# Six blocks of the second mixer's output product moved ahead, and the scores' maximum moved ahead of the gate

### What does this kernel compute?

```python
def hybrid_mixer(x, mix_norm, w_in, conv_w, conv_b, dt_bias, a_log, d_skip, ssd_norm, rel_bias, w_out):
    h = rms_norm(x, mix_norm)
    proj = h @ w_in
    ...  # z, xbc, dt, q, k, v are slices of proj
    y = ssd_chunked(xs, dt, a, bmat, cmat, d_skip).reshape(bsz, seqlen, SSD_INNER)
    y = rms_norm(y * jax.nn.silu(z), ssd_norm)
    att = chunked_rel_attention(q, k, v, rel_bias)
    return jnp.concatenate([y, att], axis=-1) @ w_out

def second_block(x, ...):
    x = x + 0.5 * swiglu(rms_norm(x, ffn1_norm), ffn1_w_gate, ffn1_w_up, ffn1_w_down)
    x = x + hybrid_mixer(x, mix_norm, w_in, ...)
    x = x + 0.5 * swiglu(rms_norm(x, ffn2_norm), ffn2_w_gate, ffn2_w_up, ffn2_w_down)
    return rms_norm(x, final_norm)
```

### What does the change do?

On TensorE the output product becomes a function over a list of (row, block) pairs. The first six of the list, blocks 0 to 2 of rows 0 and 1, are issued in the last pair behind the last state-space product and ahead of the token sums; the other ninety come where the whole product stood, row 0 from block 3, row 1 from block 3, then rows 2 to 7. The rows' banks go 1, 3, 0, 2 instead of 0, 1, 2, 3, and the first gate product of the feed-forward waits for a later residual row, since its bank is now row 6's. On VectorE the maximum of the second head stands ahead of gate 0 in every pair; in the three looped pairs normalise stands ahead of gate 1 too. The weights are laid out on the host in the list's order.

```diff
--- before.py
+++ after.py
@@ -77,6 +77,14 @@
 ADA_HEAD = 4 * P
 
 
+
+
+
+OUT2_EARLY = 6
+OUT2 = [(_m, _k) for _k in range(3) for _m in range(2)]
+OUT2 = sorted(OUT2) + [(0, _k) for _k in range(3, 12)] + [(1, _k) for _k in range(3, 12)]
+OUT2 += [(_m, _k) for _m in range(2, KD) for _k in range(12)]
+OUT2_BANK = [1, 3, 0, 2]
 SPLIT_BEFORE = {U_HEAD: 0}
 for _from, _to, _n in ((U_HEAD, U_OUT1, 7 * HEADS), (U_OUT1, U_UP1, 8), (U_UP1, U_DN1, 2 * NJ1),
                        (U_DN1, U_UPA, 24), (U_UPA, U_DNA, 2 * NJ2), (U_DNA, U_BC, 24), (U_BC, U_PAIR, 5),
@@ -714,7 +722,7 @@
                     project(bank[2 * (j % 2) + 1][:, :], u_up, 2 * j + 1, i, 4)
 
                 if n == 4:
-                    pe.wait_ge(res_done, 8 * 4 + KD - 3)
+                    pe.wait_ge(res_done, 8 * 4 + KD - 1)
                 gate(0, ready=ready)
                 if n == 4:
                     pe.wait_ge(res_done, 8 * 4 + KD)
@@ -774,6 +782,28 @@
             project(bank[4][:, :], U_PAIR, 2)
             pe.wait_ge(r["g_evac"], 6)
             pe.wait_ge(r["tr_evac"], 2)
+
+            def out2(first, end):
+                for b in range(first, end):
+                    m, k = OUT2[b]
+                    if b % BLOCKS == 0:
+                        split_wait(U_OUT2, b // BLOCKS)
+                    if m >= 4 and k == 0:
+                        pe.wait_ge(res_done, 8 * 4 + m - 3)
+                    if k < 4:
+                        pe.wait_ge(r["o_low"], k + 2)
+                    else:
+                        low_wait(40, k - 4)
+                    xh, xl = (tile_of(MH, k), tile_of(ML, k)) if k < 4 else (tile_of(YH, k - 4), states_low(k - 4))
+                    wh, wl = (part(W, U_OUT2, b // BLOCKS, b % BLOCKS) for W in (WH, WL))
+                    to = bank[OUT2_BANK[m % 4]][:, :]
+                    mm(to, wl, xh, start=(k == 0), stop=False)
+                    mm(to, wh, xh, start=False, stop=False)
+                    last = mm(to, wh, xl, start=False, stop=(k == 11))
+                    if b % BLOCKS == BLOCKS - 1:
+                        last.then_inc(unit_done, 1)
+                    elif k == 11:
+                        last.then_inc(r["yms"], 1)
 
             def pair(t, is_last):
 
@@ -873,6 +903,8 @@
                 pe.wait_ge(r["y_skip"], 2 * t + 3)
                 heads_y(1, 2)
                 if is_last:
+                    pe.wait_ge(r["z_silu"], 8)
+                    out2(0, OUT2_EARLY)
                     pe.wait_ge(r["yss_done"], 8)
                     token_sums(4).then_inc(r["yms"], 1)
                     turn(1)
@@ -891,28 +923,7 @@
             pair(3, True)
 
 
-            for m in range(KD):
-                if m == 1:
-                    pe.wait_ge(r["z_silu"], 8)
-                if m >= 4:
-                    pe.wait_ge(res_done, 8 * 4 + m - 3)
-                for k in range(12):
-                    b = m * 12 + k
-                    if b % BLOCKS == 0:
-                        split_wait(U_OUT2, b // BLOCKS)
-                    if k < 4:
-                        pe.wait_ge(r["o_low"], k + 2)
-                    else:
-                        low_wait(40, k - 4)
-                    xh, xl = (tile_of(MH, k), tile_of(ML, k)) if k < 4 else (tile_of(YH, k - 4), states_low(k - 4))
-                    wh, wl = (part(W, U_OUT2, b // BLOCKS, b % BLOCKS) for W in (WH, WL))
-                    mm(bank[m % 4][:, :], wl, xh, start=(k == 0), stop=False)
-                    mm(bank[m % 4][:, :], wh, xh, start=False, stop=False)
-                    last = mm(bank[m % 4][:, :], wh, xl, start=False, stop=(k == 11))
-                    if b % BLOCKS == BLOCKS - 1:
-                        last.then_inc(unit_done, 1)
-                    elif k == 11:
-                        last.then_inc(r["yms"], 1)
+            out2(OUT2_EARLY, len(OUT2))
             silu_up(4, U_UPB, NJ2, NJ1 + NJ2, 48)
             ffn_down(U_DNB, NJ2, NJ1 + NJ2, 5)
             sum_squares(5)
@@ -1621,11 +1632,15 @@
                     select(0, 1, t + 1)
                 times_g(1, 0)
                 times_g(1, 1)
+                biased_max(1)
                 gate(0)
-                biased_max(1)
                 skip(1)
-                gate(1)
-                normalise(1)
+                if is_last:
+                    gate(1)
+                    normalise(1)
+                else:
+                    normalise(1)
+                    gate(1)
                 def ssd_norm(tiles):
                     for k in tiles:
                         STT(tile_of(MIX, k), tile_of(MIX, k), v("ssd_norm_2", k), bank[4][:, :], ALU.mult, ALU.mult).then_inc(r["ynorm"], 1)
@@ -1655,7 +1670,7 @@
                 else:
                     dve.wait_ge(r["yms"], m // 2 + 2)
                 x = tile_of(XT, m)
-                STT(x, bank[m % 4][:, :], one[:, :], x, ALU.mult, ALU.add).then_inc(res_done, 1)
+                STT(x, bank[OUT2_BANK[m % 4]][:, :], one[:, :], x, ALU.mult, ALU.add).then_inc(res_done, 1)
                 dve.wait_ge(res_done, 8 * 4 + m + 1)
                 low_of_x(m, 48, "ffn2_norm_2")
                 if m % 4 == 3:
@@ -1738,7 +1753,8 @@
         parts += [xbc[t:t + 1], z[t:t + 1], qkv[t:t + 1], qkv[4 + t:5 + t], xbc[4 + t:5 + t],
                   qkv[8 + t:9 + t], z[4 + t:5 + t], b]
     w_out = _blocks(w["w_out_2"]).reshape(KD, 12, P, P)
-    parts.append(_units(np.concatenate([w_out[:, KD:], w_out[:, :KD]], 1).reshape(-1, P, P)))
+    w_out = np.concatenate([w_out[:, KD:], w_out[:, :KD]], 1)
+    parts.append(_units(np.stack([w_out[m, k] for m, k in OUT2])))
     parts += ffn2(2)
     stream = np.concatenate(parts)
     assert stream.shape == (N_UNITS, P, UNIT), stream.shape
```

### What did one profiled run look like?

The page is one execution under the profiler, slowest core; times in us unless marked ns, Lnnn a source line. Parts: engine busy times, 40 slices in busy tenths (PEclk is TensorE's granted clock), DMA queues, the critical chain, the costliest instruction groups (busy, mean ns, idle before and its releaser), DMA issues.

```text
span 2022.8 us, 25020 instructions
## 1 busy us (share of the span) xinstructions
PE 1943.0 (96%) x8654; PEld 1559.7 (77%) x8654; DVE 972.6 (48%) x1099; ACT 837.1 (41%) x1072; POOL 791.6 (39%) x353
## 2 busy tenths in 40 slices
PE   2999999998999999999999999999998999999998
PEld 1777777776788888888888888777676788888886
DVE  6666666666534333223344331447786634344323
ACT  2566666663455554223232222355555323232221
POOL 4222222224344444444444444432222344444443
PEclk9999999999899999999999999899999999999999
DMA  6233333331222222222222233222111222222321
GB/s 274 103 126 124 124 123 126 124 125 69 75 94 97 95 94 102 94 102 85 99 98 93 95 104 107 79 84 73 67 68 54 73 93 94 97 100 93 104 104 73
DMA packets 54324, 202.59 MB, mean 100 GB/s; under 512 B 6032, under 2 KB 6160, under 8 KB 53392
## 3 DMA queue, kind: packets, MB, share of 16 engines
q1 hardware_dynamic: 54288, 202.10, 28.3%
HBM read 199.98 MB, written 2.10 MB: 100 GB/s over the span
## 4 chain that ended last, share of the span: by engine, by line
PE 90%; DVE 5%; issue 1%; ACT 1%; POOL 1%; DMA 1%; DVEq 0%; SPq 0%; ACTq 0%; POOLq 0%
PE bank L543 26%; PE bank L548 26%; PE bank L544 26%; PE bank L909 1%; PE bank L910 1%; PE bank L911 1%; PE bank L654 1%; PE bank L628 1%; PE bank L663 1%; POOL SS L448 1%; DVE MIX L1571 1%; DVE SQ L1573 1%; DMA XT<-in_xt 1%; PE bank L814 1%; DVE MIX L1246 1%
## 5 line engine op out<-in xcount | busy, mean ns | idle before, releaser
L456 POOL TENSOR_TENSOR WL<-ring,WH 128x1024 fp32r<-128x1024 f32 x309 | 755.2, 2444 | 1164.3 <-ACT WH L934 1164.2
L543 PE MATMUL bank<-HH,WL 128*128 128x512 f32 x1864 | 744.8, 400 | 9.8 <-ACT HH L955 4.4
L544 PE MATMUL bank<-HH,WH 128*128 128x512 f32 x1864 | 731.4, 392 | 0.0
L934 ACT ACTIVATE WH<-ring 128x1024 fp32r<-128x1024 f32 x317 | 335.5, 1060 | 935.7 <-PE bank L548 865.9
L548 PE MATMUL bank<-HL,WH 128*128 128x512 f32 x1864 | 464.1, 391 | 0.9 <-DVE HL L1246 0.8
L543 PEld LDWEIGHTS bank<-HH,WL 128*128 128x128 f32 x1864 | 353.3, 190 | 92.9 <-issue 13.6
L544 PEld LDWEIGHTS bank<-HH,WH 128*128 128x128 f32 x1864 | 353.4, 190 | 76.1 <-issue 4.3
L548 PEld LDWEIGHTS bank<-HL,WH 128*128 128x128 f32 x1864 | 351.1, 188 | 76.0 <-DVE HL L1246 3.2
L544 PE MATMUL bank<-FH,WH 128*128 128x512 f32 x544 | 211.8, 389 | 0.0
L543 PE MATMUL bank<-FH,WL 128*128 128x512 f32 x544 | 211.7, 389 | 0.0
L548 PE MATMUL bank<-FL,WH 128*128 128x512 f32 x544 | 135.0, 389 | 0.0
(11 more groups left out here) (266 smaller groups left out, 1825.6 us busy)
## 6 DMA issues: line engine op xcount, KB each, us to landing
ring<-in_stream SPq DMA_DIRECT2D x365, 512.0 KB, 3.2
ARENA<-in_ada SPq DMA_DIRECT2D x6, 1024.0 KB, 18.3
XT<-in_xt SPq DMA_DIRECT2D x1, 2048.0 KB, 12.2
result<-XT SPq DMA_DIRECT2D x4, 512.0 KB, 2.7
vec<-in_vec SPq DMA_DIRECT2D x1, 220.0 KB, 2.5
```

The lines of the kernel that those rows point to most:

```text
L456: nc.gpsimd.tensor_tensor(WL[:, slot, :], ring[:, u % RING, :], WH[:, slot, :].bitcast(F32), ALU.subtract).then_inc(w_low, 1)
L543: mm(out_ap, part(WL, base, loc, k), xh(k), start=(start and k == 0), stop=False)
L544: mm(out_ap, part(WH, base, loc, k), xh(k), start=False, stop=False)
L934: A(WH[:, split_at(base, loc)[1], :], ring[:, u % RING, :], ACT.Copy).then_inc(w_high, 1)
```

### What were the times without the change?

| what | before |
|---|---|
| median of 3 runs | 2024.4 us |
| profiled execution, its own time | 2024.56 us |
| its span | 2022.8 us |
| TensorE busy | 1943.0 us (96%) |
| VectorE busy | 972.6 us (48%) |
| ScalarE busy | 837.1 us (41%) |
| GpSimd busy | 791.6 us (39%) |
| chain that ended last | PE 90%, DVE 5% |

### What did the forecast say?

The prediction took TensorE, busy 96% of the span, to bound the kernel. Its terms, 3.6 + 1.9 + 2.5 + 2.1 = 10.1 us of gain, gave 2014.3 us, range 2011 to 2018.5.

### Faster or slower?

Run time stayed within half a per cent, down by 0.31%.

The kernel with the change takes 2018.96 us (median of 7 runs, 2015.05 to 2020.3) against 2024.58 us before (7 runs). The ratio is 0.9969, with a 95% interval of 0.996 to 0.9978: faster by 4.5 to 8.1 us, where 10.1 us had been forecast.

What follows compares the result with a forecast made beforehand.

Steps and rivals of the forecast that it cites:

- The normalisation's three waits go: Looped head pairs: TensorE's 1.2 us waits for VectorE before turning the probabilities vanish, 3 x 1.2 = 3.6 us.
- The sum of squares comes 1.9 us earlier: Last pair: gate 0 runs after GpSimd's weight split, product 0.69 instead of 2.84 us; sum about 1.9 us earlier.
- The clock holds once the wait is mostly filled: Last pair, token sums to values: full clock saves about 3.9 us, other waits take back 1.4, leaving 2.5 us.
- this case too, at 2.5 us less: Last pair, after the wait: the clock falls as before, making the gain some 2.5 us less.
- The first row keeps its length: Output product, first row: no shortening by its three moved blocks, as it waits for low parts that follow the spread.
- The second row is shorter by three blocks: Output product, second row: three blocks issued earlier make it 2.1 us shorter.
- The way to no gain that the forecast feared: First-row gaps halve the clock for 18 blocks in two rows: 12.4 us more, about 2026.7 us; slower given 0.04.

### Why was the prediction half right?

The forecast was a gain of 10.1 us, to 2014.3 us in a range of 2011 to 2018.5; measured were 5.6 us in the medians, and 4.5 to 8.1 us by the interval. The direction was right, the size about half. The median of 2018.96 us lies just above that range; the forecast had started from 2024.4 us, and by the ratio of 0.9969 that makes 2018.1 us, just inside.

**The main cause is the order of VectorE's work in the pairs, not the moved blocks.** With VectorE's new order alone (the maximum ahead of gate 0, and in the looped pairs normalise ahead of gate 1) the kernel took 2018.94 us, as with the whole change (2018.96); with the six blocks ahead alone it took 2024.18 us, 0.9999 of before (0.999 to 1.0008).

- *The normalisation's three waits go, 3 x 1.2 = 3.6 us.* Right, and a little low: the waits are gone, and the stretch from the pairs' start to the last state-space product became 4.27 us shorter, 1.42 us for each looped pair.
- *The sum of squares comes 1.9 us earlier.* Right, 1.93 us, and by the forecast's mechanism. The gate's product ran after GpSimd's weight split and took 0.69 us instead of 2.84 us. The Trainium skill, page "GPSIMD Engine Reference", section "1. Specifications", names VectorE instructions with two SBUF inputs among those that contend with GpSimd; this trace agrees with these two numbers. The square, 0.69 instead of 2.73 us, won about as much, and a wait of 2.18 us for the scores took about half of it back.
- *The clock holds once the wait is mostly filled, worth 2.5 us.* Wrong; the forecast had named this case too, at 2.5 us less. A wait of 2.05 us was left, and the granted clock fell to 0.50 within a microsecond of its end; the stretch from the token sums to the end of the values went from 9.05 to 8.66 us, 0.4 us. With the rest of the wait filled by repeated matmuls the clock stayed at 1.00 in the profile and the stretch took 6.66 us, 2.4 us less than before: the price was right, its condition was not met.
- *The first row keeps its length, held by the low parts.* The forecast gave nothing for the three blocks taken out of this row, since the row ends by the low parts of the gated tiles, which VectorE and GpSimd write. Right about that, and wrong about the length: it took 1.85 us more. The forecast took the low parts' own speed as given. The earlier blocks freed a weight slot sooner, GpSimd's split moved into VectorE's low parts (three in 5.01 instead of 2.85 us), and TensorE waited 1.6 us for them. With the split held until they were written, they took 2.84 us and the row 9.98 us, against 9.96 us before the change.
- *The second row is shorter by three blocks, 2.1 us.* Right, 2.06 us; but the first row's 1.85 us eat it.

Added up in this order, the two profiled executions differ by 4.27 + 1.93 + 0.39 - 1.85 + 2.06 = 6.80 us, where 3.6 + 1.9 + 2.5 + 0 + 2.1 had been forecast. The missing 3.3 us are the clock's 2.1 and the first row's 1.85, less 0.7 that the pairs gave more. The way to no gain that the forecast feared, gaps in the first row that drop the clock to half for two rows (2026.7 us), did not come: the row has 4.2 us of waits, and the granted clock was 1.00 from 1573.3 to 1590 us.

That the profiles differ by 6.9 us and the medians by 5.6 is within the scatter, since the runs of the change lie from 2015.05 to 2020.3 us. That scatter also leaves open, by the medians, what the held split (1.2 us by the stages) and the filled wait (2.0 us) are worth.

### What carries over to other kernels?

Moving work into an engine's idle time does not move the end of that idle time if another engine's chain sets it: here 4.1 us of moved matmuls shortened the wait and left its end where it was, while a reordering of the waited-for engine moved the end. The moved work earns only where it is missing later. The second row, three blocks shorter, gave 2.06 us; the first, three blocks shorter too, gave nothing even with the split held (9.98 us against 9.96), since it ends by the low parts. Work that finishes earlier also frees its buffers earlier: look up which engine refills them, and what that engine then meets, before the saved time is counted. A VectorE instruction with two SBUF inputs is worth placing outside GpSimd's instructions, 0.69 against 2.84 us here.

### What had not been expected of the hardware

The granted clock fell after an idle time of 2.05 us here, and where it fell varied. With the same 2.05 us, the kernel in which GpSimd's split waits for VectorE's low parts ran the token sums in 1.05 us and the turning in 1.31 us; the spread (1.73 us) and the values (3.32 us) met the half clock (start us, us, instruction, idle before and its releaser):

```profile
1562.85 1.05 PE L569 MATMUL bank<-ones,SS 128*128 128x1 f32 x8 [2.05 <-DVE SS L1587]
...
1565.52 1.73 PE L574 MATMUL bank<-RT,ones 128*128 128x512 f32 x2
1567.17 3.32 PE L870 MATMUL bank<-ARENA 128*64 128x512 f32 x16
```

It also fell with no idle time at all. In the profile of the kernel with VectorE's order alone, TensorE was busy without a gap from 1366 to 1388 us, and the granted clock was 0.50 from 1381 to 1384 us, at the end of the second head's scores, whose matmuls have 64 rows, and behind them (stretch, its length, busy PE, PEld, DVE, ACT, POOL; PEclk, DMA share, GB/s):

```profile
1380.00:1381.00 1.00, 1.00 (x5) 0.58 (x5) 0.00 (x0) 1.00 (x1) 1.00 (x1) 1.00 0.00 0
1381.00:1382.00 1.00, 1.00 (x4) 0.40 (x5) 0.52 (x2) 0.97 (x3) 1.00 (x2) 0.50 0.00 0
```

In the other five profiles it was 1.00 there. In the profile with the wait filled by repeated matmuls the same happened from about 1476 to 1480 us. Both made the stretch of the pairs 1.6 us longer (212.24 and 212.22 against 210.64 us). Outside the second mixer, too, the experiments' profiles show such dips with TensorE busy throughout: near 934 us in three of them, and between 1651 and 1663 us in three, where before and after the change have none. What sets them off was not tested; their size is that of the differences which the medians could not tell apart.
